# Expert weights requested expert by expert, and the down product moved between gate and up of the following item

**Profile.** The page is one execution under the profiler, slowest core; times in us unless marked ns, Lnnn a source line. Parts: engine busy times, 40 slices in busy tenths (PEclk is TensorE's granted clock), DMA queues, the critical chain, the costliest instruction groups (busy, mean ns, idle before and its releaser), DMA issues. The chain is left out here.

```text
span 2701.4 us, 33603 instructions
## 1 busy us (share of the span) xinstructions
PE 2512.8 (93%) x12943; PEld 1534.0 (57%) x12944; DVE 1056.0 (39%) x2206; ACT 370.9 (14%) x747; POOL 43.0 (2%) x64
## 2 busy tenths in 40 slices
PE   6998999999999799997999989998999999988998
PEld 2543333333333233335878857867876887756786
DVE  1243122221121122224382258756996433244433
ACT  2122111111111111111122110011002000132001
POOL 0000000000000000000000000000100000000000
PEclk8998999999999899998989999999999999999999
DMA  8604999999997899998433368844997543141442
GB/s 333 264 9 165 427 429 429 428 429 428 428 429 335 341 428 429 428 410 313 167 125 133 148 222 331 289 162 155 379 380 273 195 166 109 69 156 36 144 165 100
DMA packets 188020, 728.26 MB, mean 270 GB/s; under 512 B 9758, under 2 KB 103292, under 8 KB 159156
## 3 DMA queue, kind: packets, MB, share of 16 engines
q1 hardware_dynamic: 168324, 651.29, 61.6%
q0 software_dynamic: 19632, 76.09, 7.1%
HBM read 726.30 MB, written 1.05 MB: 269 GB/s over the span
## 5 line engine op out<-in xcount | busy, mean ns | idle before, releaser
L1498 PE MATMUL bank<-experts_raw,experts_xs 128*64 128x512 f32 x2112 | 475.9, 600 | 15.9 <-DMA experts_raw<-in_w_up 13.6
L1498 PEld LDWEIGHTS bank<-experts_raw,experts_xs 128*64 128x64 f32 x2112 | 147.9, 138 | 334.5 <-issue 295.1
L2384 PE MATMUL bank<-big,ffn_actT 128*128 128x512 f32 x704 | 309.1, 592 | 0.0
L1498 PE MATMUL bank<-experts_raw,tiled_act_s 128*64 128x512 f32 x1056 | 240.4, 601 | 51.7 <-DMA experts_raw<-in_w_down 50.5
L1797 PE MATMUL bank<-hT,ring 128*128 128x256 f32 x1024 | 225.0, 383 | 4.1 <-DMA ring<-in_w_in 2.9
L1797 PEld LDWEIGHTS bank<-hT,ring 128*128 128x128 f32 x1024 | 196.7, 192 | 32.9 <-issue 5.8
L2384 PEld LDWEIGHTS bank<-big,ffn_actT 128*128 128x128 f32 x704 | 130.6, 190 | 148.3 <-issue 148.3
L1632 DVE COPY tiled_spread<-bank 128x256 f32<-128x256 f32 x33 | 14.0, 425 | 441.2 <-PE bank L1534 441.2
L1498 PEld LDWEIGHTS bank<-experts_raw,tiled_act_s 128*64 128x64 f32 x1056 | 71.1, 137 | 199.1 <-issue 122.4
L2259 PEld LDWEIGHTS bank<-hT,big 128*128 128x128 f32 x1408 | 164.4, 193 | 18.5 <-issue 18.5
L2259 PE MATMUL bank<-hT,big 128*128 128x128 f32 x1408 | 165.5, 276 | 0.3 <-DVE hT L454 0.3
(11 more groups left out here) (478 smaller groups left out, 2629.3 us busy)
## 6 DMA issues: line engine op xcount, KB each, us to landing
experts_raw<-in_w_gate SPq DMA_DIRECT2D x64, 2048.0 KB, 23.7
experts_raw<-in_w_up SPq DMA_DIRECT2D x64, 2048.0 KB, 25.1
experts_raw<-in_w_down SPq DMA_DIRECT2D x64, 2048.0 KB, 25.5
big<-in_ffn_w_gu SPq DMA_DIRECT2D x88, 1024.0 KB, 9.4
ring<-in_mod_w POOLq DMA_DIRECT2D x30, 2048.0 KB, 10.7
big<-in_ffn_w_down SPq DMA_DIRECT2D x44, 1024.0 KB, 5.0
ring<-in_w_in SPq DMA_DIRECT2D x16, 2048.0 KB, 8.6
mla_wm<-in_w_mod SPq DMA_DIRECT2D x24, 1024.0 KB, 6.7
```

The lines of the kernel that those rows point to most:

```text
L1498: last = nc.tensor.matmul(bank[b][h * HALF:(h + 1) * HALF, :], stationary(kt), raw[p][:, k, h * C:(h + 1) * C], start=kt == 0, stop=kt == ...
L2384: last = nc.tensor.matmul(bank[b][:], actT[:, s, f, t * P:(t + 1) * P], wd[:, s, f, n * 512:(n + 1) * 512], start=start and f == 0, stop=s ...
```

**Old kernel.**

- median of three runs: 2707.42 us (2702.99 to 2712.85)
- profiled execution, own time: 2703.1 us
- span of the profile: 2701.4 us
- mean granted TensorE clock: 0.972 of full speed
- TensorE busy: 2512.8 us, 93% of the span
- bytes read from HBM: 726.30 MB, mean 269 GB/s over the span
- expert weights: 3 x 64 transfers of 2048 KB
- matmuls of gate and up, of down (line 1498): 475.9 us busy, 240.4 us busy

**Reference program.**

```python
def expert_block(args):
    xb, e = args
    g = jnp.minimum(xb @ w_gate[e] + b_gate[e], SWIGLU_LIMIT)
    u = jnp.clip(xb @ w_up[e] + b_up[e], -SWIGLU_LIMIT, SWIGLU_LIMIT)
    act = g * jax.nn.sigmoid(SWIGLU_ALPHA * g) * (u + 1)
    return act @ w_down[e] + b_down[e]
...
y_pairs = ys[dest] * pair_gate[:, None]
return jnp.zeros_like(h).at[pair_tok].add(y_pairs)
```

**Patch.** SyncE requests each expert's gate, up and down weights in that order, for experts 1 to 31. TensorE's loop runs gate of item e, then down of item e - 1, then the gather of e + 1 and the turn of gate, then up of e. ScalarE's copy of the down bank moves between its copies of the gate and the up bank. The products, the transfers and their sizes stay as they are.

```diff
             def load(e, m):
                 last = ended(e - 1)
                 ...
-            load(1, 0)
-            load(1, 1)
-            with sp.Fori(2, E) as e:
-                load(e, 0)
-                load(e, 1)
-                load(e - 1, 2)
-            load(E - 1, 2)
+            with sp.Fori(1, E) as e:
+                for m in range(3):
+                    load(e, m)
             core.first_w_in_2(sp)
...
-            def gate_up(e):
+            def gate(e):
                 after(pe, xs_ready, e)
                 after(pe, g_taken, e)
                 expert = expert_at(pe, e)
                 product(expert, 0, G, lambda kt: tiles(xs)[:, kt % 4, kt // 4, :])
-                gather(e + 1)
+                return expert
+
+            def up(e, expert):
                 after(pe, u_taken, e)
                 product(expert, 1, U, lambda kt: tiles(xs)[:, kt % 4, kt // 4, :])
...
-            gate_up(0)
+            first = gate(0)
+            gather(1)
+            up(0, first)
...
             with pe.Fori(1, items) as e:
-                gate_up(e)
+                expert = gate(e)
+                down(e - 1)
+                gather(e + 1)
                 turn(e + 1, g_rows, g_copied, G, g_turned)
+                up(e, expert)
                 spreading(e - 1, x_copied, e + 1)
-                down(e - 1)
                 after(pe, spread_ready, e)
                 turn(e + 1, x_rows, x_copied, X, x_turned)
                 turn(e + 1, u_rows, u_copied, U, u_turned)
                 scatter(e - 1)
...
-            take_gu(0)
+            take_g(0)
+            take_u(0)
             take_x(1)
             with act.Fori(1, items) as e:
-                take_gu(e)
+                take_g(e)
                 take_y(e - 1)
+                take_u(e)
                 take_x(e + 1)
```

More of the change, by code:

```diff
@@ L1588, in take_y, with take_g, take_u @@
                 run(ys[:], bank[Y][:], ACT.Copy).then_inc(y_copied, 1)
-            def take_gu(e):
+            def take_g(e):
                 after(act, used[PARTS - 1], e + 1)
                 run(g_rows[:], bank[G][:], ACT.Copy).then_inc(g_copied, 1)
+            def take_u(e):
                 take_rows(e + 1)
```

**Predicted.** The weights' transfers were taken to set the pace, at 429 GB/s and 29.3 us an expert. The terms 28 - 10 + 7 gave plus 25 us, 2733 us, expected between 2706 and 2750.

**After the run.** Slower: a run takes 0.99% more time than it did.

| | before | after |
|---|---|---|
| median | 2705.2 us (2701.89 to 2712.85, 4 runs) | 2731.7 us (2728.05 to 2739.27, 4 runs) |
| profiled execution, own time | 2703.1 us | 2731.0 us |
| span of the profile | 2701.4 us | 2729.3 us |
| mean granted TensorE clock | 0.972 | 0.977 |

The ratio is 1.0099, 95% interval 1.0075 to 1.0123: 26.5 us slower, and not by a slower clock. In the profiles the experts' stage, from the first request for gate weights to the end of the last scatter, grew from 984.5 to 1012.6 us, by 28.0 us of the spans' 27.9.

What follows compares the result with a forecast made beforehand.

Steps and rivals of the forecast that it cites:

- the reuse loop of down's buffers: From one down request to the next: 30.2 to 30.4 us against 29.3, plus 28 us over some 28 experts.
- 10 us at the expert with two items: Where that expert leaves the transfer queue empty, the new order gives back part of 28.6 us: minus 10 us.
- empty stretches of 4, 6 and 8 us: Replay of the expert with two items in the new order: queue empty this long, instead of 28.6 us in all.
- 7 us at the end: Last down product waits for up of the same item, the turns and VectorE: plus 7 us.
- a way to come out faster: At down's request, up's queued transfers hide the transfer's start, the loop costs nothing: about 2700 us; chance of faster 0.14.

**Why the prediction held, and where two of its terms did not.**

The kernel became 26.5 us slower, and the main cause is as forecast: the reuse loop of down's buffers. Before, down of an expert was requested behind gate and up of the next expert, which were still in the queue, and landed some 25 us later; the queue stayed full, and the weights came at 429 GB/s, one expert in 29.36 us. After, the request for expert e waits for down of the item before, which follows gate of e, so it goes out 7.1 us after gate's last weights arrive, when up's 4 MB behind them have moved but for about the last 1 us. The queue then runs nearly dry for some 0.7 us. Down's first transfer lands 8.3 us after its request, three more transfers bring the next gate weights at 23.0 us, and 7.1 us of products lead to the next request: 30.08 us an item, so 0.72 us lost in each of about 29 items, 21 us. Taking one transfer of 4.9 us out of the loop, by running down between the two halves of gate, brought the kernel to 2705.5 us against 2707.7 before, with the order of the requests and of the transfers as changed; putting the 1.8 us gather into the loop made it 2784.1 us.

- The forecast put the loop at 30.2 to 30.4 us against 29.3, plus 28 us. The mechanism was right and the term too large: 30.08 against 29.36 is plus 21 us. The sum of rows was 0.1 to 0.3 us above the measured loop and the old item 0.06 us longer than its bytes over the rate; in a difference of 0.7 us such small errors made the term a third too large.
- The forecast gave back 10 us at the expert with two items, from empty stretches of 4, 6 and 8 us in place of 28.6 (28.7 by the rates that it started from). This step failed. By the rate in the three windows from 840 to 930 us, (3 x 429 - 420 - 264 - 212) / 429 x 30 = 27.3 us are missing; 1.5 to 2 of them are the ordinary loss of the items in these windows, so 25 to 26 remain, and only some 3 us came back. The down requests at 867.67 and 923.48 us say the same: 55.81 us apart instead of 30.08, 25.7 us more. The first stretch is the one that was too small. Gate's second half, all of down, the gather and a turn stand ahead of up, so up started only at 873.39 us and ended 10.2 us after its last weights had landed (requested at 850.56 us, 19.7 us to landing), where in an ordinary item of the kernel before, only the half product of 3.65 us came after that landing. The second item's gate product, which frees gate's buffers, came behind it at 884.89 us and let the next gate request out only at 888.80 us, 21 us after down's at 867.67. Down's second transfer, requested at 871.1, landed 9.6 us later at 880.7, and the next gate transfer, at 8.3 us to landing, at 897.1: of these 16.4 us 4.9 are its own, so this stretch alone is empty for about 11 us and not 4. The other two, reckoned in the same way, are 6 and 9 us, near the forecast.
- The forecast added 7 us at the end. Measured: the last transfer landed, by its request at 1227.68 and 9.9 us to landing, at 1237.6 us, and the last scatter ended at 1252.72, 15.1 us later; before, the last half of down started on landing at 1220.47 and the scatter ended at 1226.91, 6.4 us later. That is plus 8.7 us, read from the two traces and not tried by itself. After, the last down waits for VectorE's activation (1.41 us) behind up and the turns, and no longer for its weights.
- The sum, 21 - 3 + 8.7 = 26.7 us, stands beside 26.5 measured and 25 forecast (2707.4 + 25 is 2732 us, not the 2733 given). The forecast's errors of +7 us in the loop and -7 us at the expert with two items cancelled, so that the sum came this close is luck. About 1 us of the stage's 28.0 us lies at its start and is not assigned.
- The forecast also named a way to come out faster, that the start of a transfer hides behind up's transfers and the loop costs nothing. This does not happen here: only about 1 us of up is left when the request comes, and down's first transfer takes 8.3 us to land, as into an empty queue. It does happen when down runs between the halves of gate: 10.7 us to landing, behind queued transfers, and 428 GB/s.

The Trainium skill, DMA: Bandwidth & Descriptors, section Anatomy of one DMA, fits a transfer from the GpSimd path as about 2.0 us plus its bytes over 436 GB/s. An estimate by that page for these 2,048 KB would be 6.8 us. The trace has 8.2 and 8.3 us for requests from SyncE, another path, so the measurement decides. With the page's figure in place of 8.3 us, again an estimate, the loop would be 28.6 us, shorter than 29.36, and would have cost nothing.

**What to carry to other kernels.**

When buffers are reused, a saturated queue does not only need requests in the order of use: follow each buffer's loop, from request through landing, all transfers queued behind it and the products that free it, to the next request, and compare it with the time that the transfers need at full rate. Here a loop 0.7 us longer than that cost 0.7 us in every turn, while the DMA share still read 1.00. When a replay decides a term, carry through it the place of every product in the engine's order, and not only the landing times.

**What the runs showed of the hardware that was not expected.**

The shortfall hid in the share of busy DMA: 417 GB/s showed 1.00 where 429 showed 1.01, so the rate was the column to read.

After a wait of TensorE its granted clock was sometimes lower. In the kernel with the requests alone in the new order and TensorE's order as before (3050.0 us), after 11.5 us without work, the gate product took 9.86 us instead of 7.09, and the windows of that kernel show the granted clock at 0.50 of full speed, the lower of the two levels (1.2 GHz), during the wait and into the product:

```profile
448.00:454.00 6.00, 0.00 (x0) 0.00 (x0) 0.00 (x0) 0.00 (x0) 0.00 (x0) 0.50 1.00 426
454.00:460.00 6.00, 5.50 (x14) 1.69 (x16) 0.00 (x0) 0.00 (x0) 0.00 (x0) 0.50 1.01 431
460.00:466.00 6.00, 6.00 (x30) 1.91 (x28) 0.00 (x0) 0.60 (x1) 0.00 (x0) 0.99 1.01 431
```

With down between the two halves of gate, a wait of 1.98 us at 435 us was followed by a half of gate that took 5.35 us instead of 3.65, at a granted clock of 0.72 from 436 to 442 us. The changed kernel's two waits of 1.0 to 1.3 us in an item left the clock at 1.00, and its mean of 0.977 is not below the 0.972 of before.
